# Rotating projected tiles after the softmaxes are combined, in the dense heads of a two-layer encoder

## The chip, the cores and the metric

The kernel runs on one core of a Trainium2 chip. The metric is the device time of one execution in microseconds (us), the median of several runs.

## The reference, cut to what matters

Two layers, 1,024 real tokens and 16 meta tokens. Each layer mixes three groups of heads; the change lies in the dense group, `diff_attention`, whose queries and keys are projected from the hidden rows and rotated (`rotary`) first.

```python
def rotary(x, cos, sin):
    xf = x.astype(jnp.float32)
    x1, x2 = jnp.split(xf, 2, axis=-1)
    return jnp.concatenate([x1 * cos - x2 * sin, x2 * cos + x1 * sin], axis=-1).astype(x.dtype)

def diff_attention(q, k, v, lam, key_ok):
    ...
    def attend(q_blk):
        s = jnp.einsum('bqhcd,bkhcd->bhcqk', q_blk, k).astype(jnp.float32) * scale
        s = jnp.where(key_ok, s, NEG)
        p = jax.nn.softmax(s, axis=-1)
        a = p[:, :, 0] - lam * p[:, :, 1]
        return jnp.einsum('bhqk,bkhv->bqhv', a.astype(v.dtype), v)
    ...

def mixer_layer(...):
    h = jnp.pad(x @ w_in, ((0, 0), (PAD, 0), (0, 0)))
    ...
    qb = rotary(qb.reshape(bsz, lp, 2 * B_HEADS, B_QK_DIM), cos, sin).reshape(bsz, lp, B_HEADS, 2, B_QK_DIM)
    kb = rotary(kb.reshape(bsz, lp, 2 * B_HEADS, B_QK_DIM), cos, sin).reshape(bsz, lp, B_HEADS, 2, B_QK_DIM)
    ...
    ob = diff_attention(qb, kb, vb, lam, valid)
    ...
```

## The kernel before

The four dense heads B0 to B3 are passed one after the other, in steps of 128 queries: nine steps a head in the first layer, eight in the second. In step t TensorE computes the scores of the next step, transposes the rotated tiles of the step before, waits for `b_comb` (the combined probabilities of step t), transposes those in three parts, projects one or two tiles of the next head's queries and keys (`made`) into PSUM bank 7, and multiplies the transposed probabilities by the values. ScalarE copies transposes out of PSUM and computes both exponentials of the next step (`exps`), the second one behind its copy of the third part of the transposes. VectorE takes the two row maxima of the next step, rotates the projected tile out of bank 7 (`qk_rope`), combines the two softmaxes of the next step (`combine`) and finishes the step before (`finish`). The first two steps of a head in layer 0, and the first three in layer 1, make two tiles (doubled steps), and both use bank 7: TensorE starts the second when VectorE has read the first. Five steps of layer 0 and three of layer 1 make one tile (single steps), the last two make none; head B3 has no next head, so nothing is made there. Every engine takes its instructions in the order of the program.

Of the kernel before, what the change touches and what calls it, by code (L numbers as in the profile page):

```python
# [59 lines left out]
def rows(t):  # L60
    return META if t == MT else P
# [138 lines left out]
def b_steps(l, nx):  # L200

    n = q_tiles(l)
    made = [[] for _ in range(n)]
    if nx:
        doubled = TILES - (n - 2)
        x = 0
        for t in range(n - 2):
            for _ in range(2 if t < doubled else 1):
                made[t].append(x)
                x += 1  # L210
    return [(t, made[t], made[t - 1] if t else []) for t in range(n)]


def b_step(l, g, t, k):
    steps = [(h, u) for h in B_HEADS for u in range(q_tiles(l))]
    i = steps.index((g, t)) + k
    return steps[i] if 0 <= i < len(steps) else None
# [178 lines left out]
def build(nc, x, meta, emb_ln_g, emb_ln_b, w_in, w_out, a_sink, b_lam, c_lb_logits, norm_cols,  # L396
# [161 lines left out]
    def head_no(g):  # L558
        return int(g[1])

    def slot_of(g):
        return (head_no(g) + 1) % 2

    def bank(key):
        return BANK[key][0]
# [6 lines left out]
    def wait_filled(eng, key):  # L572
        b, n = BANK[key]
        eng.wait_ge(filled[b], n + 1)

    def wait_read(eng, key):
        b, n = BANK[key]
        eng.wait_ge(released[b], n + 1)
# [883 lines left out]
    def _(dve):  # L1462
        n_vec = [0]

        def then(ins):
            n_vec[0] += 1
            ins.then_inc(vec, 1)
            dve.wait_ge(vec, n_vec[0])
# [6 lines left out]
        def lo_of_rows(what, l, t):  # L1475
            for j in range(2):
                key = (what, l, t, j)
                dve.wait_ge(hi_split, T_SPLIT[key])
                tt(h_rows(hT_lo, j, t),  # L1479
                   psum[:, bank(key), :].rearrange("p (k c) -> p k c", k=4)[:, :, 0:rows(t)],  # L1480
                   h_rows(hT_hi, j, t).bitcast(F32), ALU.subtract).then_inc(released[bank(key)], 1)
# [81 lines left out]
        def y_slot(l, g, t):  # L1563
            n = Y_OUT[l, g, t]
            s = n % Y_SLOTS
            before = (n - 1) // Y_SLOTS if s else n // Y_SLOTS - 1
            if before > 0:
                dve.wait_ge(y_saved[s], 16 * before)
            return s
# [80 lines left out]
        def rope(key, dst, n, tmp):  # L1650

            _, l, g, x, t = key
            src = psum[:, bank(key), 0:n * HD]
            base = bank(key) * 512
            cs = view(cos_sb, 0, P, t * HD, [[0, n], [1, HD]])
            wait_filled(dve, key)
            if x == "kv":
                dve.wait_ge(a_kv_out, A_KV[l, t])
            if ROPE[l, g, x, t] > 1:

                dve.wait_ge(roped, ROPE[l, g, x, t] - 1)
            tt(view(tmp, 0, P, 0, [[HD, n], [1, HD]]), src.rearrange("p (n c) -> p n c", n=n), cs, ALU.mult)
            for to, frm in ((0, HD // 2), (HD // 2, 0)):
                ins = tt(view(tmp, 0, P, 256 + to, [[HD, n], [1, HD // 2]]),  # L1664
                         view(psum, 0, P, base + frm, [[HD, n], [1, HD // 2]]),
                         view(sin_sb, 0, P, t * HD + to, [[0, n], [1, HD // 2]]), ALU.mult)
            ins.then_inc(released[bank(key)], 1)
            wait_read(dve, key)
            return lambda: tt(dst, tmp_half(tmp, 0, n, dst), tmp_half(tmp, 256, n, dst), ALU.add).then_inc(roped, 1)
# [93 lines left out]
        def qk_rope(l, g, t):  # L1763
            add = rope(("unit", l, g, "qk", t), nat_b[:, t % 2, :], 4, rb)
            if t >= 2:
                wait_filled(dve, ("qkT", l, g, t - 2))
            elif g != "B0":
                wait_filled(dve, ("qkT", l, B_HEADS[head_no(g) - 1], TILES - 1))
            add()

        def qk_lo(l, g, t):
            sl = slot_of(g)
            head_lo(("qkT", l, g, t), l, g, "qk", qk_b[:, sl, 0:2, cols(t)], qk_b[:, sl, 2:4, cols(t)])

        def meta_bound(l, g):

            n = q_tiles(l)
            sl = slot_of(g)
            for c in range(2):
                wait_read(dve, ("meta", l, g, c))  # L1780
                if n == TILES:
                    then(nc.vector.tensor_reduce(meta_max[0:META, sl, c, MT:TILES], meta_s[0:META, sl, c, MT:TILES, :],
                                                 AX.X, ALU.max))
                then(nc.vector.tensor_reduce(meta_max[:, sl, c, 0:REAL], meta_s[:, sl, c, 0:REAL, :], AX.X, ALU.max))
                if n == TILES:
                    ts(meta_max[0:META, sl, c, MT:TILES], meta_max[0:META, sl, c, MT:TILES], -SCALE, None, ALU.mult)
                then(ts(meta_max[:, sl, c, 0:REAL], meta_max[:, sl, c, 0:REAL], -SCALE, None, ALU.mult))

        def pass_b(l, g, nx):
            def maximum(step, c):  # L1790
                g, t = step
                n = B_STEP[l, g, t]
                m, i = rows(t), n % 2
                key = ("s", l, g, t, c)
                b = bank(key)
                wait_filled(dve, key)
                then(nc.vector.tensor_reduce(row_max[0:m, i, c:c + 1], psum[0:m, b:b + 2, :], AX.XY, ALU.max))  # L1797
                stt(neg_max[0:m, i, c:c + 1], row_max[0:m, i, c:c + 1], -SCALE, meta_max[0:m, slot_of(g), c, t:t + 1],  # L1798
                    ALU.mult, ALU.min).then_inc(b_max, 1)

            def combine(step):
                g, t = step
                n = B_STEP[l, g, t]
                m, i, j = rows(t), n % 2, n % 4
                for c in range(2):
                    wait_read(dve, ("s", l, g, t, c))
                then(tt(inv_sum[0:m, j, 2:4], row_sum[0:m, i, 0:4:2], row_sum[0:m, i, 1:4:2], ALU.add))
                then(nc.vector.reciprocal(inv_sum[0:m, j, 0:2], inv_sum[0:m, j, 2:4]))
                stt(fscale[0:m, j, :], inv_sum[0:m, j, 0:1], 1.0 / P, inv_sum[0:m, j, 0:1], ALU.mult, ALU.mult)
                then(tt(coef[0:m, j, 1:2], inv_sum[0:m, j, 1:2], inv_sum[0:m, j, 2:3], ALU.mult))  # L1810
                then(tt(coef[0:m, j, 0:1], coef[0:m, j, 1:2], neg_lam[0:m, l:l + 1], ALU.mult))
                stt(p0_b[0:m, i, 0:TOK], p1_b[0:m, :], coef[0:m, j, 0:1], p0_b[0:m, i, 0:TOK],  # L1812
                    ALU.mult, ALU.add).then_inc(b_comb, 1)

            def finish(step):
                if step is None:
                    return
                g, t = step
                n = B_STEP[l, g, t]
                m, j = rows(t), n % 4  # L1820
                dve.wait_ge(rstd_ready, RSTD[l, g, t])
                then(stt(coef[0:m, j, 1:2], rstd[0:m, t, 0:1], 1.0 - LAM_INIT[l], inv_sum[0:m, j, 0:1],  # L1822
                         ALU.mult, ALU.mult))
                s = y_slot(l, g, t)
                stt(y_stage[0:m, s, 0:P], o_b[0:m, n % 2, :], coef[0:m, j, 1:2], vg_b[0:m, head_no(g), t, P:2 * P],  # L1825
                    ALU.mult, ALU.mult).then_inc(b_y, 1)

            if g == "B0":
                maximum((g, 0), 0)
                maximum((g, 0), 1)  # L1830
                combine((g, 0))
            for t, made, before in b_steps(l, nx):
                after = b_step(l, g, t, 1)
                if after and after[1] == 0:
                    meta_bound(l, after[0])
                if after:
                    maximum(after, 0)
                for x in before[0:1]:
                    qk_lo(l, nx, x)
                if after:  # L1840
                    maximum(after, 1)
                for x in before[1:]:
                    qk_lo(l, nx, x)
                for x in made[0:1]:
                    qk_rope(l, nx, x)
                if after:
                    combine(after)
                for x in made[1:]:
                    qk_rope(l, nx, x)
                finish(b_step(l, g, t, -1))  # L1850
                if not nx and t >= Y_LAG:
                    lo_of_rows("y", l, t - Y_LAG)
            if not nx:
                finish((g, q_tiles(l) - 1))
# [94 lines left out]
```

## Time and profile before

| | before |
|---|---|
| median of 3 runs | 2089.75 us (2083.58 to 2102.2) |
| profiled execution, its own time | 2094.05 us |
| its span in the profile | 2092.8 us |
| mean granted TensorE clock | 0.932 of full speed |
| TensorE matmul busy | 1848.6 us (88% of the span) |
| VectorE busy | 1214.7 us (58%) |
| ScalarE busy | 880.9 us (42%) |
| GpSimd busy | 356.9 us (17%) |
| passes of the dense heads, 620 to 980 us: TensorE, VectorE, ScalarE busy | 309.5, 259.7, 201.5 of 360 us |
| passes of the dense heads, 1660 to 1980 us: the same | 272.7, 222.7, 175.0 of 320 us |

The busy times are sums over one profiled execution. Matmuls overlap in the pipeline, and their ends are modelled. In a timeline a line gives the start and the length in us, the engine, the line of the kernel, what is written from what, and in brackets how long the engine sat idle before it and what released it.

### The profile page before, as it was taken

Reading aid. Unit: us, or ns where it says so; the run is one execution under the profiler, and the core shown is the slowest. Engines: PE = TensorE matmul, PEld = TensorE weight load, DVE = VectorE, ACT = ScalarE, POOL = GpSimd, SP = SyncE. Lnnn points to the kernel's source line nnn. Section 1 sums busy time; section 2 is a strip of 40 time slices with the busy share of each in tenths; the row PEclk is TensorE's granted clock in tenths of the full one; section 3 lists DMA queues with packets and bytes.
Section 4 is the critical chain, followed back from the end, with each engine's and each line's share of the span. In section 5 each row is a group of like instructions: output and inputs, shape, how many; then the busy total and the mean of one; then the engine's idle time right before and its main releaser. Section 6 shows DMA issues by size and latency. Waiting matters only on the chain. (4 is left out here: it accounts for less than half of the span.)

```text
span 2092.8 us, 37167 instructions
## 1 busy us (share of the span) xinstructions
PE 1848.6 (88%) x14474; PEld 1704.8 (81%) x14474; DVE 1214.7 (58%) x2785; ACT 880.9 (42%) x2768; POOL 356.9 (17%) x122
## 2 busy tenths in 40 slices
PE   3898999999979898969988989999998798988896
PEld 3888988899868787857988888889998787876696
DVE  7584584344456777774176745834453566677615
ACT  4334334245415554654053343342452254645603
POOL 4410211120120101010353102112102101011024
PEclk9899998999889998998999998999998899998998
DMA  6100100110110000032121001001001000002222
GB/s 229 61 21 11 52 21 24 36 37 9 31 41 5 28 8 26 9 127 89 41 101 52 21 12 50 21 28 45 24 11 49 21 8 26 29 6 87 82 91 81
DMA packets 97133, 91.69 MB, mean 44 GB/s; under 512 B 5120, under 2 KB 87280, under 8 KB 96960
## 3 DMA queue, kind: packets, MB, share of 16 engines
q1 hardware_dynamic: 96960, 89.31, 13.2%
q8 instruction: 117, 1.92, 0.4%
q14 instruction: 56, 0.46, 0.1%
HBM read 68.13 MB, written 21.17 MB: 43 GB/s over the span
## 5 line engine op out<-in xcount | busy, mean ns | idle before, releaser
L772 PE MATMUL psum<-w_hi,hT_hi 128*128 128x256 f32 x2400 | 714.5, 298 | 31.1 <-DVE rb L1664 15.0
L772 PE MATMUL psum<-w_hi,hT_lo 128*128 128x256 f32 x2400 | 691.5, 288 | 0.0
L772 PE MATMUL psum<-w_lo,hT_hi 128*128 128x256 f32 x2400 | 690.6, 288 | 0.0
L772 PEld LDWEIGHTS psum<-w_hi,hT_hi 128*128 128x128 f32 x2400 | 470.9, 196 | 43.6 <-issue 26.8
L772 PEld LDWEIGHTS psum<-w_hi,hT_lo 128*128 128x128 f32 x2400 | 470.7, 196 | 0.0
L772 PEld LDWEIGHTS psum<-w_lo,hT_hi 128*128 128x128 f32 x2400 | 469.8, 196 | 0.0
L740 POOL CAST w_hi<-w_raw 128x2048 fp32r<-128x2048 f32 (+1 forms) x42 | 81.7, 1946 | 1133.5 <-DMA w_raw<-in_w_in 1133.0
L1062 PE MATMUL psum<-vg_b,aT_b 128*128 128x128 f32 (+3 forms) x1224 | 175.9, 292 | 29.8 <-ACT aT_b L1364 29.5
L1062 PEld LDWEIGHTS psum<-vg_b,aT_b 128*128 128x128 f32 (+3 forms) x1224 | 152.7, 191 | 47.4 <-ACT aT_b L1364 33.9
L742 POOL TENSOR_TENSOR w_lo<-w_raw,w_hi 128x2048 fp32r<-128x2048 f32 (+1 forms) x42 | 187.9, 4473 | 3.4
L1797 DVE TENSOR_REDUCE row_max<-psum 128x1 f32<-128x1024 f32 x136 | 165.6, 1217 | 30.7 <-PE psum L910 30.5
L910 PE MATMUL psum<-qk_b 64*128 64x512 f32 (+2 forms) x1224 | 152.2, 387 | 18.6 <-ACT p_b L1354 17.5
L1354 ACT ACTIVATE p_b<-psum,neg_max 128x1024 f32<-128x1024 f32 x136 | 149.9, 1102 | 0.0
L910 PEld LDWEIGHTS psum<-qk_b 64*128 64x128 f32 (+1 forms) x1224 | 105.4, 204 | 43.7 <-issue 22.8
L1364 ACT COPY aT_b<-psum 128x384 f32<-128x384 f32 (+1 forms) x204 | 88.2, 461 | 64.9 <-PE psum L1047 63.7
L737 POOL TENSOR_TENSOR w_raw<-w_raw,norm_w 128x1536 f32<-128x1536 f32 x8 | 24.6, 3074 | 525.1 <-DMA w_raw<-in_w_out 525.1
L772 PE MATMUL psum<-hT_hi,w_hi 128*128 128x346 f32 (+1 forms) x288 | 102.6, 356 | 10.1 <-DVE hT_lo L1479 10.1
L1047 PE MATMUL psum<-ident,p_b 128*128 128x128 f32 (+1 forms) x612 | 96.5, 293 | 15.3 <-DVE p_b L1812 6.0
L1047 PEld LDWEIGHTS psum<-ident,p_b 128*128 128x128 f32 (+1 forms) x612 | 75.1, 154 | 32.8 <-DVE p_b L1812 13.5
L1912 DVE SCALAR_TENSOR_TENSOR hbuf<-hbuf,psum 128x256 f32<-128x256 f32 (+1 forms) x68 | 28.4, 418 | 125.6 <-PE psum L772 125.6
L772 PE MATMUL psum<-hT_hi,w_lo 128*128 128x346 f32 (+1 forms) x288 | 99.4, 345 | 0.0
L772 PE MATMUL psum<-hT_lo,w_hi 128*128 128x346 f32 (+1 forms) x288 | 99.1, 344 | 0.0
(163 smaller groups left out, 2914.6 us busy)
## 6 DMA issues: line engine op xcount, KB each, us to landing
w_raw<-in_w_in SPq DMA_DIRECT2D x52, 512.0 KB, 4.7
h_dram<-hbuf SPq DMA_DIRECT2D x16, 512.0 KB, 2.6
w_raw<-in_w_out SPq DMA_DIRECT2D x8, 1024.0 KB, 5.0
hbuf<-h_dram SPq DMA_DIRECT2D x16, 512.0 KB, 5.9
qk_b<-y_dram SPq DMA_DIRECT2D x16, 512.0 KB, 3.3
y_dram<-y_stage SPq DMA_DIRECT2D x96, 64.0 KB, 1.6
w_raw<-in_w_in SPq DMA_DIRECT2D x6, 1024.0 KB, 5.4
hbuf<-in_x SPq DMA_DIRECT2D x8, 512.0 KB, 7.8
```

Source lines behind the costliest of these rows:

```text
L737: pool.tensor_tensor(scaled_rows, scaled_rows, view(norm_w, 0, P, l * 6, [[1, 6], [0, n]]), ALU.mult).then_inc(w_scaled, 1)
L740: pool.tensor_copy(w_hi[:, i % 2, :, 0:n], raw).then_inc(w_hi_done, 1)
L742: pool.tensor_tensor(w_lo[:, i % 2, :, 0:n], raw, w_hi[:, i % 2, :, 0:n].bitcast(F32), ALU.subtract).then_inc(w_split, 1)
L772: last = nc.tensor.matmul(out_ap, lhs[a](k), rhs[b](k), start=k == 0 and a + b == 0, stop=k == KT - 1 and b == 1)
L910: last = [nc.tensor.matmul(out_of(r), q_of(a, r), k_of(b, r), start=i == 0, stop=i == 2) for r in range(2)]
L1047: last = nc.tensor.transpose(psum[:, b, i * P:i * P + m], p0_b[0:m, B_STEP[l, g, t] % 2, k * P:(k + 1) * P], ident[0:m, 0:m])
L1062: last = nc.tensor.matmul(psum[0:m, b, 0:P], aT_b[0:kr, k, 0:m], vg_b[0:kr, head_no(g), k, 0:P], start=k == 0, stop=k == TILES - 1)
L1354: nc.scalar.activation(probs[:, 0:REAL * P].rearrange("p (i n) -> p i n", i=2), psum[0:m, b:b + 2, :], ACT.Exp, scale=SCALE, bias=neg_max[ ...
L1364: nc.scalar.copy(aT_b[:, 3 * j:3 * j + 3, 0:m], psum[:, b, 0:3 * P].rearrange("p (k c) -> p k c", k=3)[:, :, 0:m])\
L1797: then(nc.vector.tensor_reduce(row_max[0:m, i, c:c + 1], psum[0:m, b:b + 2, :], AX.XY, ALU.max))
L1912: then(stt(part, part, ALPHA, psum[0:rows(t), bank(key), 0:CW], ALU.mult, ALU.add))
```

## The change

Within each step of a dense head, VectorE's instructions change order: `combine` of the next step is issued ahead of the rotation of the first projected tile, where it stood between the rotations of the first and the second. Nothing is added or left out, and the other engines' programs stay as they are.

```diff
                 for x in before[1:]:
                     qk_lo(l, nx, x)
-                for x in made[0:1]:
-                    qk_rope(l, nx, x)
                 if after:
                     combine(after)
-                for x in made[1:]:
+                for x in made:
                     qk_rope(l, nx, x)
                 finish(b_step(l, g, t, -1))
```

## Rows read from the trace of the kernel before

**Rows 1.** Who waited for L1664, the rotation: us in total, times.

```profile
  PE psum L772: 15.0, 15
```

**Rows 2.** Timeline of a doubled step, layer 0: start, length, engine, line, [idle <-releaser].

```profile
635.79 0.42 DVE L1662 TENSOR_TENSOR rb<-psum,cos_sb 128x256 f32<-128x256 f32 x1 [1.56 <-PE psum L772]
...
636.09 0.22 ACT L1354 ACTIVATION_READ_ACCUMULATOR p_b<-psum,neg_max 128x1 f32 x1
...
636.76 0.36 PE L772 MATMUL psum<-w_hi,hT_hi 128*128 128x256 f32 x1 [1.00 <-DVE rb L1664]
```

**Rows 3.** Timeline of a single step, layer 0.

```profile
686.43 0.43 DVE L1662 TENSOR_TENSOR rb<-psum,cos_sb 128x256 f32<-128x256 f32 x1 [1.10 <-PE psum L772]
...
686.76 0.20 ACT L1354 ACTIVATION_READ_ACCUMULATOR p_b<-psum,neg_max 128x1 f32 x1
...
687.63 0.15 DVE L1807 TENSOR_TENSOR inv_sum<-row_sum 128x2 f32<-128x2 f32 x1
...
689.69 0.15 DVE L1822 SCALAR_TENSOR_TENSOR coef<-rstd,inv_sum 128x1 f32<-128x1 f32 x1
```

## The prediction

> In the passes of the dense heads TensorE sets the pace: in single steps it runs without a wait, and in each of the 15 doubled steps it stops about 1.0 us before the second projection until the rotation has emptied bank 7 [rows 1]. The change removes no work. It lets the combination start earlier and puts the rotation behind it, and the combination needs the second exponential.
>
> Doubled steps. The projection is done when the rotation starts at 635.79, the exponential's sum lands only at 636.09 + 0.22 = 636.31, and TensorE goes on at 636.76, 0.97 after the rotation began [rows 2]. A combination takes 689.69 - 687.63 = 2.06 us [rows 3]. In the new order bank 7 comes free at about 636.31 + 2.06 + 0.97 = 639.34, 2.6 us later than now. Nothing in TensorE's program can fill that wait, so 15 doubled steps cost 15 x 2.6 = 39 us.
>
> Single steps. VectorE begins the rotation at 686.43, but could begin the combination only at 686.96, when the sum is out [rows 3]. Its step then ends 0.53 us later. The next row maximum, and through it the next exponential, moves with it, so VectorE and ScalarE form a loop that is longer than TensorE's step, and TensorE comes to wait for the rotated tile. The first such step of a head still has some slack; 24 steps cost at most 24 x 0.53 = 13 us, I take 10.
>
> The gain is small: where TensorE waits for combined probabilities it is mostly at the start of a head, behind steps that rotate nothing and do not change.
>
> The sum is 39 + 10 = 49 us, so 2139 us. The strongest way to the other side: TensorE's longer pauses are given back, by a higher granted clock behind them (0.932 on average now) and by waits that would have come later in the step anyway, and with the earlier combination it ends at about 2088 us.
>
> I predict 2139 us, with a range of 2118 to 2154 us, and chances of 0.02 for faster by over 1%, 0.08 for within 1%, and 0.90 for slower by over 1%.

## The result, and the profile after

The change made the kernel slower.

| | before | after |
|---|---|---|
| median of 4 runs | 2090.94 us (2083.58 to 2102.2) | 2159.68 us (2151.41 to 2169.78) |
| ratio, 95% interval | | 1.0326 (1.0288 to 1.0364) |
| profiled execution, its own time and span | 2094.05, 2092.8 us | 2151.41, 2150.1 us |
| mean granted TensorE clock in it | 0.932 | 0.926 |
| TensorE, VectorE, ScalarE busy | 1848.6, 1214.7, 880.9 us | 1863.3, 1194.9, 883.7 us |

The profiled execution after is the fastest of its four. In the others the mean granted clock was 0.923, 0.921 and 0.920, and the time 2155.0, 2164.37 and 2169.78 us: the less clock, the longer.

Who waited for the rotation, after; this answers to [rows 1].

```profile
  PE psum L772: 56.4, 15
```

The same 15 waits last 56.4 us instead of 15.0. The timeline of the doubled step of [rows 2], after:

```profile
636.19 0.21 ACT L1354 ACTIVATION_READ_ACCUMULATOR p_b<-psum,neg_max 128x1 f32 x1
...
636.50 0.16 DVE L1807 TENSOR_TENSOR inv_sum<-row_sum 128x2 f32<-128x2 f32 x1 [2.24 <-ACT p_b L1354]
...
638.57 0.42 DVE L1662 TENSOR_TENSOR rb<-psum,cos_sb 128x256 f32<-128x256 f32 x1
...
639.53 0.55 PE L772 MATMUL psum<-w_hi,hT_hi 128*128 128x256 f32 x1 [3.64 <-DVE rb L1664]
```

VectorE now stands idle for 2.24 us until the second exponential's sum is out, combines, and only then reads bank 7. TensorE waits 3.64 us instead of 1.00. The timeline of single steps, after, answers to [rows 3]:

```profile
681.13 0.16 DVE L1807 TENSOR_TENSOR inv_sum<-row_sum 128x2 f32<-128x2 f32 x1 [1.73 <-ACT p_b L1354]
...
683.20 0.42 DVE L1662 TENSOR_TENSOR rb<-psum,cos_sb 128x256 f32<-128x256 f32 x1
...
684.52 0.44 PE L904 MATMUL psum<-ident,nat_b 128*128 128x128 f32 x2 [0.47 <-DVE nat_b L1669]
...
693.04 0.44 PE L904 MATMUL psum<-ident,nat_b 128*128 128x128 f32 x2 [0.49 <-DVE nat_b L1669]
```

TensorE now waits for the rotated tile, and the step is 693.04 - 684.52 = 8.52 us long. Before the change the transposes of rotated tiles came without a wait, 7.96 us apart:

```profile
682.14 0.44 PE L904 MATMUL psum<-ident,nat_b 128*128 128x128 f32 x2
...
690.10 0.44 PE L904 MATMUL psum<-ident,nat_b 128*128 128x128 f32 x2
```

Two more views show what the prediction had no term for. First, TensorE's waits over the whole execution (us in total, times, longest), before:

```profile
PE psum L904 <- DVE qk_b L1680: 36.3, 19, 5.7
...
PE psum L772 <- DVE rb L1664: 15.0, 15, 1.0
```

and after:

```profile
PE psum L772 <- DVE rb L1664: 56.4, 15, 4.1
...
PE psum L904 <- DVE qk_b L1680: 20.0, 19, 1.9
...
PE psum L904 <- DVE nat_b L1669: 10.2, 24, 0.6
```

The waits in doubled steps grew by 41.4 us and those in single steps by 10.2 us, but the wait for `qk_b` (the low parts that VectorE takes out of bank 6) shrank by 16.3 us. Second, the windows that hold the pass of B0 in layer 0 (start and end, length, busy us and instructions of PE, PEld, DVE, ACT, POOL, granted clock, DMA share, GB/s), before:

```profile
628.00:710.00 82.00, 76.06 (x633) 66.94 (x633) 59.48 (x157) 45.89 (x144) 0.00 (x0) 0.98 0.02 7
```

and after:

```profile
628.00:722.00 94.00, 81.37 (x628) 71.83 (x629) 58.10 (x156) 45.34 (x142) 0.00 (x0) 0.90 0.02 6
```

Nearly the same number of matmuls falls into the two windows (633 and 628), and TensorE was busy for 5.3 us longer at a lower granted clock, 0.90 instead of 0.98.

### The profile page after: what moved, and what is told of

Same layout as the page of the kernel before. It is cut to its first block and busy times, and to the rows that moved or that the text cites. A ratio compares the mean times of both kernels' runs of the same rounds, so it can differ in the third digit from the quotient of the medians.

```text
span 2150.1 us, 37167 instructions
## 1 busy us (share of the span) xinstructions
PE 1863.3 (87%) x14474; PEld 1719.9 (80%) x14474; DVE 1194.9 (56%) x2785; ACT 883.7 (41%) x2768; POOL 357.6 (17%) x122
## 5 line engine op out<-in xcount | busy, mean ns | idle before, releaser
L772 PE MATMUL psum<-w_hi,hT_hi 128*128 128x256 f32 x2400 | 725.0, 302 | 72.4 <-DVE rb L1664 56.4
L772 PE MATMUL psum<-w_hi,hT_lo 128*128 128x256 f32 x2400 | 702.2, 293 | 0.0
L772 PE MATMUL psum<-w_lo,hT_hi 128*128 128x256 f32 x2400 | 700.9, 292 | 0.0
L772 PEld LDWEIGHTS psum<-w_hi,hT_hi 128*128 128x128 f32 x2400 | 481.7, 201 | 85.1 <-issue 68.2
L772 PEld LDWEIGHTS psum<-w_hi,hT_lo 128*128 128x128 f32 x2400 | 481.6, 201 | 0.0
L772 PEld LDWEIGHTS psum<-w_lo,hT_hi 128*128 128x128 f32 x2400 | 480.8, 200 | 0.0
L1062 PE MATMUL psum<-vg_b,aT_b 128*128 128x128 f32 (+3 forms) x1224 | 175.7, 292 | 33.2 <-ACT aT_b L1364 33.1
L1047 PE MATMUL psum<-ident,p_b 128*128 128x128 f32 (+1 forms) x612 | 91.4, 281 | 19.5 <-DVE p_b L1812 7.5
```

The source lines that it names most:

```text
L772: last = nc.tensor.matmul(out_ap, lhs[a](k), rhs[b](k), start=k == 0 and a + b == 0, stop=k == KT - 1 and b == 1)
L1047: last = nc.tensor.transpose(psum[:, b, i * P:i * P + m], p0_b[0:m, B_STEP[l, g, t] % 2, k * P:(k + 1) * P], ident[0:m, 0:m])
L1062: last = nc.tensor.matmul(psum[0:m, b, 0:P], aT_b[0:kr, k, 0:m], vg_b[0:kr, head_no(g), k, 0:P], start=k == 0, stop=k == TILES - 1)
```

## The experiments

**The new order in single steps alone.** Doubled steps rotate the first tile ahead of the combination, as before the change.

```diff
+                first = 1 if len(made) == 2 else 0
+                for x in made[:first]:
+                    qk_rope(l, nx, x)
                 if after:
                     combine(after)
-                for x in made:
+                for x in made[first:]:
                     qk_rope(l, nx, x)
```

> New order in the 24 single steps alone, old order in the 15 doubled steps. Theory: the doubled steps carry most of the loss, so this costs only the wait for the rotated tile that the trace of the changed kernel shows, 10.2 us in 24 waits (8.52 instead of 7.96 us a step), and the waits behind rotations in doubled steps stay at 15 us: about 2091 + 10 = 2101 us, between 2097 and 2108. Rival, that the lengthened loop of VectorE and ScalarE in single steps is the main cause: 2130 us or more.

Measured: 2106.98 us, 1.0066 (1.0050 to 1.0082) of before. TensorE's waits:

```profile
PE psum L904 <- DVE qk_b L1680: 35.3, 19, 5.7
...
PE psum L772 <- DVE rb L1664: 15.1, 15, 1.0
PE psum L904 <- DVE nat_b L1669: 10.3, 24, 0.6
```

The wait for `nat_b` is there in full, the other two are as before the change. TensorE is busy for 1848.8 us, as before the change (1848.6 us). Single steps carry about 14 us; as the main cause they are out.

**The new order in doubled steps alone.** The same edit with `first = 1 if len(made) == 1 else 0`.

> New order in the 15 doubled steps alone, old order in single steps. Theory: TensorE's wait for bank 7 grows from 1.0 to 3.6 us in each (15 to about 56 us in all), about 16 us come back at the transposes that waited for VectorE, and the longer pauses cost some 20 us more through TensorE's granted clock: about 2091 + 41 - 16 + 25 = 2141 us, between 2130 and 2152. Rival, single steps are the main cause: 2110 us or less.

Measured: 2144.77 us, 1.0253 (1.0232 to 1.0274). The waits:

```profile
PE psum L772 <- DVE rb L1664: 58.8, 15, 6.6
...
PE psum L904 <- DVE qk_b L1680: 22.3, 19, 2.7
```

The mean granted clock was 0.925, and TensorE was busy for 1864.4 us, about 16 us longer than before the change. The doubled steps carry about 53 us. The two parts add up to the whole: 0.66% and 2.53% against 3.26%.

**The second tile in another bank.** The kernel after the change, with the second projected tile of a doubled step in PSUM bank 6, which is free there.

```diff
-                for x in made:
+                for x in made[0:1]:
                     add(("unit", l, nx, "qk", x), 7)
                 add(("aT", l, g, t, 2), 6)
+                for x in made[1:]:
+                    add(("unit", l, nx, "qk", x), 6)
```

> The changed kernel, with the second tile of a doubled step in PSUM bank 6, which is free there, instead of bank 7. Theory: the wait of TensorE behind the rotation, 56.4 us in the changed kernel and 15.0 us before the change, is gone in all 15 steps, and the cost of the single steps stays (10 us): 2091 - 15 + 10 = 2086 us, up to 2100 if waits show elsewhere. Rival, that the order on VectorE itself lengthens the doubled steps (through the next row maxima) and not the bank: 2130 us or more.

Measured: 2094.65 us, 1.0002 (0.9984 to 1.0020), a little above the 2086 us of the theory. The wait for `rb` ahead of the projections is gone from the list, and what stays is

```profile
PE psum L906 <- DVE qk_b L1682: 37.3, 19, 4.8
...
PE psum L906 <- DVE nat_b L1671: 10.3, 24, 0.6
...
PE psum L906 <- DVE rb L1666: 4.6, 3, 2.3
```

The last line is new: three times the transposes that follow in bank 6 wait for a rotation. VectorE's order is the new one here, and nearly the whole loss is gone. So the order costs what it does because bank 7 is held while VectorE combines. The 16 us given back at `qk_b` are lost again in this kernel, which has no long pauses. The old order with the second tile in bank 6 was not run, so what the order still costs with that bank is not shown.

**Work in the pause.** The kernel after the change, with 24 spare matmuls between the two projections of a doubled step, into the bank of the step's output, which the real product overwrites later.

```diff
+            def spare(t, x):
+                key = ("o", l, g, t)
+                i = CHUNK[l, nx, "qk"] % 2
+                wait_free(pe, key)
+                split_product(
+                    psum[:, bank(key), 0:CW],
...
+                if len(made) == 2:
+                    spare(t, made[0])
                 for x in made[1:]:
                     project(l, nx, "qk", x)
```

The lines left out name the operands, which are those of the first projection.

> The changed kernel, with 24 spare matmuls (the first projection of the step once more, written to the bank of the step's output, whose contents are overwritten later) between the two projections of each doubled step: TensorE works 2.8 us of the 3.6 us that it would wait, and nothing that others wait for comes later. If a part of the loss is the granted clock, which falls behind the longer pauses, the clock stays up and the time falls from 2160 to about 2135 to 2145 us. Rival, the clock plays no part and the loss is waits alone: 2160 us as without the spare work, within 5.

Measured: 2137.46 us, 1.0214 (1.0190 to 1.0237), clear of the 1.0326 (1.0288 to 1.0364) without the spare work. Three stretches around doubled steps of layer 0, first of the kernel after the change:

```profile
640.00:660.00 20.00, 15.46 (x106) 14.34 (x105) 7.76 (x20) 5.95 (x18) 0.00 (x0) 0.84 0.01 1
660.00:675.00 15.00, 14.10 (x104) 12.75 (x105) 7.26 (x19) 6.23 (x19) 0.00 (x0) 0.90 0.02 6
735.00:755.00 20.00, 15.11 (x98) 13.98 (x99) 9.99 (x25) 5.96 (x18) 6.21 (x2) 0.84 0.00 0
```

then with the spare work in the pauses:

```profile
640.00:660.00 20.00, 17.48 (x142) 16.29 (x142) 8.98 (x25) 5.95 (x18) 0.00 (x0) 1.00 0.00 1
660.00:675.00 15.00, 13.88 (x112) 12.07 (x112) 9.92 (x27) 7.41 (x22) 0.00 (x0) 1.00 0.04 10
735.00:755.00 20.00, 18.31 (x148) 16.38 (x148) 11.30 (x28) 6.22 (x19) 2.72 (x1) 1.00 0.02 5
```

The granted clock is 1.00 there instead of 0.84 to 0.90, and over the whole execution it is 0.934 to 0.940 in the four runs, where the kernel before the change had 0.930 to 0.936. TensorE still waits 12.7 us for bank 7. With the spare work, an estimated 15 x 2.8 = 42 us from its matmuls at 0.12 us each, that makes about 55 us, as long as the pauses were without it (56.4 us). So the spare work stands in the pauses, and bank 7 comes free no earlier. It made the kernel 22 us faster, so about that much of the loss is clock and not waiting. TensorE's wait for `qk_b` is 25.6 us here instead of 20.0, so the clock's part is, if anything, larger.

**GpSimd's subtraction left out of the kernel before.** In the trace of the kernel before, VectorE has instructions of several us on a handful of elements exactly while GpSimd subtracts. One of them, in a doubled step of the pass of B1:

```profile
723.32 4.62 POOL L742 TENSOR_TENSOR w_lo<-w_raw,w_hi 128x2048 fp32r<-128x2048 f32 x1
723.44 4.50 DVE L1822 SCALAR_TENSOR_TENSOR coef<-rstd,inv_sum 16x1 f32<-16x1 f32 x1
```

After the change, the same subtraction of that chunk runs from 736.68 for 4.61 us, and most of it falls into 3.98 us in which VectorE waits for TensorE:

```profile
740.85 0.42 DVE L1662 TENSOR_TENSOR rb<-psum,cos_sb 128x256 f32<-128x256 f32 x1 [3.98 <-PE psum L772]
...
742.05 0.14 DVE L1822 SCALAR_TENSOR_TENSOR coef<-rstd,inv_sum 16x1 f32<-16x1 f32 x1
```

Four of TensorE's waits for `qk_b` in the dense passes, each in the step behind such a subtraction, last 3.13, 5.69, 3.15 and 5.49 us before the change. In the changed kernel the same four last 0.91 us each, together 13.8 us less. The longest of them, before:

```profile
818.98 0.66 PE L904 MATMUL psum<-ident,nat_b 128*128 128x128 f32 x2 [5.69 <-DVE qk_b L1680]
```

and after:

```profile
842.94 0.41 PE L904 MATMUL psum<-ident,nat_b 128*128 128x128 f32 x2 [0.91 <-DVE qk_b L1680]
```

With the second tile in bank 6 they last 4.50 to 4.79 us.

The edit to the kernel before fills `w_lo` with zeros for three weight chunks of a layer, so it leaves out the low part of these weights:

```diff
+            if (g, name) in (("B3", "qk"), ("O", 0), ("O", 1)):
+                pool.memset(w_lo[:, i % 2, :, 0:n].bitcast(F32), 0.0).then_inc(w_split, 1)
+                return
             pool.tensor_tensor(w_lo[:, i % 2, :, 0:n], raw, ...)
```

> The kernel before the change, with GpSimd's subtraction w_raw - w_hi left out for the three weight chunks of a layer that fall into the dense passes (queries and keys of B3, output chunks 0 and 1): GpSimd fills w_lo with zeros there, so the low part of these weights is missing from the projections. Theory: GpSimd's subtraction holds up VectorE's short instructions with two operands from SBUF by up to 4.7 us, and the 16 us that the change gave back (TensorE's wait for qk_b before its transposes, 36.3 to 20.0 us) are these collisions, which the new order moves into VectorE's idle time. Then that wait falls to about 20 to 26 us here too, and the time to about 2091 - 13 = 2078 us, between 2070 and 2084. Rival, the long instructions of VectorE have another cause and GpSimd only runs at the same time: the wait stays at 35 to 37 us and the time at 2091 us.

Measured: 2071.87 us, 0.9886 (0.9842 to 0.9930) of before. The waits:

```profile
PE psum L907 <- DVE qk_b L1683: 22.7, 19, 2.8
...
PE psum L775 <- DVE rb L1667: 15.1, 15, 1.0
```

and VectorE's step beside GpSimd's fill (1.80 us, from 729.48):

```profile
729.62 0.14 DVE L1825 SCALAR_TENSOR_TENSOR coef<-rstd,inv_sum 16x1 f32<-16x1 f32 x1
```

The `qk_b` wait falls by 13.6 us without any change of order, so the collision is the cause of that part of it. The time falls by 21 us, more than the wait. In the profiled executions TensorE's busy time is 16.0 us shorter (1848.6 to 1832.6 us) at a higher granted clock (0.932 to 0.941). Whether the clock is higher because the long waits are gone, or because the low part of these weights is zero here, was not isolated.

## Why the direction was right and the size too small

The main cause of the loss is that combining the two softmaxes first keeps PSUM bank 7 occupied while TensorE wants it. This happens in the 15 doubled steps, in which two tiles of the next head's queries and keys are projected through that one bank, and the second has to wait until VectorE's rotation has read the first. TensorE's 15 waits there grew from 15.0 to 56.4 us, and its clock fell with them. With the second tile in another bank and the new order kept, the kernel took 2094.65 us, against 2159.68 with the change and 2090.94 before.

- *Doubled steps wait 2.6 us longer each, 39 us.* Right. The first one waited 3.64 instead of 1.00 us, and all 15 together 41.4 us more. Combining first in these steps alone gave 2144.77 us, about 53 us above the kernel before; TensorE was also busy for about 16 us longer in that kernel, at a lower clock, which is the step two items below.
- *Single steps (one tile each): a loop of VectorE and ScalarE that becomes longer than TensorE's step, 10 us.* Right. The step went from 7.96 to 8.52 us, and 24 waits of 10.2 us in all appeared. Combining first in these steps alone gave 2106.98 us, about 14 us more.
- *The granted clock: at nothing in the sum, and a rise behind the longer pauses as the strongest way to the other side.* This is the step that failed: the clock fell. In the pass of the first dense head of layer 0 it was 0.98 before and 0.90 after, a mixture of its two levels of 2.4 and 1.2 GHz. In the first doubled step TensorE's matmuls of 256 columns took 0.41 us behind the pause, against 0.28 before the change. Filling each pause with 24 matmuls of no use brought stretches of 0.84 to 0.90 back to 1.00 and the time from 2159.68 to 2137.46 us. So some 22 us of the 69 are clock, and without them the time would lie inside the range of 2118 to 2154 us. The Trainium skill, "TensorE: Matmul & The Clock Gate", Part 1, says that the throttled state is the default and that activity releases it. The filled pauses agree: 1.00 with them, 0.84 to 0.90 without.
- *The gain of an earlier combination is small.* TensorE's wait for the combined probabilities indeed gave nothing: 6.0 us before, 7.5 after. But the prediction missed that something would come back elsewhere: TensorE's wait for the low parts of queries and keys, which VectorE takes out of PSUM, fell from 36.3 to 20.0 us. Before the change, GpSimd's subtraction of weights stretched VectorE's short instructions, 4.50 us for one of 16 elements beside a subtraction of 4.62 us. After it, much of that subtraction falls into the time in which VectorE waits for TensorE. Leaving out the subtraction in the kernel before cut the same wait to 22.7 us. The Trainium skill, "SBUF — State Buffer", section "Who interferes with whom", states that a VectorE instruction with two inputs in SBUF contends with a GpSimd instruction that reads SBUF, and not with one that only writes it. The trace agrees: beside a GpSimd fill in place of the subtraction the same instruction took 0.14 us.

The two profiled executions close the account. Their spans differ by 57.3 us. TensorE was busy for 14.7 us longer with the same 14,474 matmuls, at a mean granted clock of 0.926 instead of 0.932, and idle for 42.6 us longer (286.8 instead of 244.2 us, the span less the busy time). The three waits above make 41.4 + 10.2 - 16.3 = 35.3 us of that. The other 7 us are spread over smaller waits, the largest for transposed probabilities from ScalarE (29.5 to 33.1 us). That the forecast of 49 us did not miss by more is luck: the 16 us that came back unforeseen offset most of what the clock cost.

The measured difference of the medians is 68.7 us, about 11 us more than that of the profiled executions. The other executions after the change were longer and had a lower clock (down to 0.920), but there is no trace of them, so how these 11 us divide between clock and waits stays open.

## What to carry to other kernels

Before an engine's queue is reordered, list for each instruction what it releases as well as what it needs: VectorE's rotation was short and released a PSUM bank that TensorE was already waiting for, while the combination put ahead of it had to wait for ScalarE first. When a change lengthens pauses of TensorE, add a term for the granted clock behind them, read from a stretch of the same kernel with such pauses; and if the pause can't be removed, useless matmuls in it can pay: here they gave back 22 us. Where buffers are short, look for another home for one tile: with the second projected tile of a doubled step in PSUM bank 6 instead of 7 the new order took as long as the old one with both tiles in bank 7 (1.0002). The old order with bank 6 was not run, so whether that bank also makes the old order faster is not shown.

## What the runs showed of the hardware

- Pauses of 3.6 to 4.1 us, in steps in which TensorE was otherwise busy, went with a mean granted clock of 0.84 to 0.90 in stretches around them. With the pauses filled it was 1.00 there, and 360 additional matmuls (15 x 24) made the whole changed kernel 1% faster (2159.68 to 2137.46 us).
- A VectorE instruction on 16 elements took 4.50 us beside a GpSimd subtraction of 4.62 us, and 0.14 us beside a GpSimd fill of the same tile. A row maximum on VectorE, which reads PSUM alone, took 1.21 us beside a subtraction, no longer than its median of 1.22 us.
